# Prologue of a decoder layer: row scale folded into the turning matmul, small loads on a second queue, h built in halves inside the mixer's block

### What does this kernel compute?

```python
def rms_norm(x, w):
    y = xf * lax.rsqrt(jnp.mean(xf * xf, axis=-1, keepdims=True) + NORM_EPS)
    return (y * w.astype(jnp.float32)).astype(x.dtype)

ada = (jax.nn.silu(c) @ w_ada + b_ada)[:, None, :]
sh1, sc1, g1, sh2, sc2, g2 = jnp.split(ada, 6, axis=-1)
h = rms_norm(x, norm1_w) * (1 + sc1) + sh1
proj = h @ w_in
...
```

### What does the change do?

- `x` is loaded first, before everything else, on SyncE's queue; the rows of the convolution states follow, and then the four `w_ada` slots. The small vectors, `wab` and the two rows of parameters are issued by ScalarE on its own queue.
- The mean square of each row is taken on the untransposed `x` by three ScalarE squares of 1024 elements with an accumulator; Sqrt and a reciprocal give one factor for a row. The eight matmuls against ones, Ln, Exp and the big product of `x` and `rstd` are gone.
- The factor goes into a diagonal matrix (`diag`), and the matmul that turns `x` uses it in place of the identity, so that it comes out scaled. The result is kept in `oT`.
- The products with `w_ada`, their turning, and the making of `h` move out of the prologue's block to the head of the mixer's. The `w_ada` slots come in the order shift half 0, scale half 0, shift half 1, scale half 1, and `h` is made in two halves of four chunks, the first one after two slots. The `wab` product waits for each chunk of `h` by itself.
- The first four `w_in` slots are issued from the mixer's block.
- Semaphore counts in later stages are adapted to the new numbers of increments.

```diff
-ADA1 = [("ada", n * HALF) for n in range(4)]
+ADA1 = [("ada", n * HALF) for n in (0, 2, 1, 3)]
...
+    @block.sync
+    def _(sp):
+        for tau in range(2):
+            sp.dma_start(xrow[:, tau, :], t["x_prompt"][0, P * tau:P * tau + P, :]).then_inc(ld_x, 16)
+        sp.dma_start(xrow[0:64, 2, :], t["x_sample"].rearrange("s t d -> (s t) d")).then_inc(ld_x, 16)
+        sp.dma_start(gstrow[:], t["state_gdn_conv"][0].rearrange("s j c -> (s j) c")).then_inc(ld_s, 16)
+        sp.dma_start(sstrow[:], t["state_sc_conv"][0].rearrange("s j c -> (s j) c")).then_inc(ld_s, 16)
+        for i in range(RING1):
+            load_slot(sp, i)
...
+    @block.scalar
+    def _(act):
+        rows = lambda a: a.rearrange("a (c p) -> (a c) p", p=P)
+        act.dma_start(crow[0:1, :], t["c_prompt"]).then_inc(ld_c, 16)
...
+        act.dma_start(vrow2[24:72, :], rows(t["b_ada"])).then_inc(ld_v, 16)
+        act.wait_ge(ld_x, 48)
+        for tau, (t0, n) in enumerate(TILE):
+            if tau:
+                act.wait_ge(power_s, tau)
+            nc.scalar.activation(squares[0:n, :], xrow[0:n, tau, :], ACT.Square, scale=D ** -0.5,
+                                 accum_out=power[0:n, tau:tau + 1]).then_inc(power_s, 1)
+        act.wait_ge(eps_s, 1)
+        nc.scalar.activation(power[:, 0:2], power[:, 0:2], ACT.Sqrt)
+        nc.scalar.activation(power[0:64, 2:3], power[0:64, 2:3], ACT.Sqrt).then_inc(root_s, 1)
+        act.wait_ge(ld_c, 32)
+        nc.scalar.activation(crow[:], crow[:], ACT.Silu).then_inc(silu_c, 1)
+        act.dma_start(wab[:], t["w_in"][0][:, C_AB:C_AB + STRIP].rearrange("(c p) n -> p c n", p=P)).then_inc(ld_w, 16)
+        act.dma_start(par[:, 0, :], t["gdn_a_log"].to_broadcast([P, H])).then_inc(ld_w, 16)
+        act.dma_start(par[:, 1, :], t["gdn_dt_bias"].to_broadcast([P, H])).then_inc(ld_w, 16)
+        for c in range(NC):
+            act.wait_ge(x_t, c + 1)
+            nc.scalar.activation(xT[:, c, :], ps[:, 3 + c % 4, 0:T], ACT.Copy).then_inc(x_s, 1)
+
+    @block.tensor
+    def _(pe):
+        pe.wait_ge(k_ident, 1)
+        pe.wait_ge(ld_v, 7 * 16)
+        nc.tensor.transpose(ps[:, 0, 0:121], vrow1[:], ident[0:121, 0:121])
+        nc.tensor.transpose(ps[:, 0, 121:193], vrow2[:], ident[0:72, 0:72]).then_inc(vec_t, 1)
+        for c in range(NC):
+            if c >= 4:
+                pe.wait_ge(x_s, c - 3)
+            for tau, (t0, n) in enumerate(TILE):
+                pe.wait_ge(diag_s, tau + 1)
+                last = nc.tensor.matmul(ps[:, 3 + c % 4, t0:t0 + n], xrow[0:n, tau, P * c:P * c + P], diag[0:n, tau, 0:n],
+                                        start=True, stop=True)
+            last.then_inc(x_t, 1)
+            if c == 3:
+                pe.wait_ge(silu_c, 1)
+                for k in range(NC):
+                    last = nc.tensor.transpose(ps[:, 0, 256 + NSEQ * k:256 + NSEQ * k + NSEQ],
+                                               crow[:, P * k:P * k + P], ident[0:NSEQ, 0:NSEQ])
+                last.then_inc(vec_t, 1)
+        pe.wait_ge(ld_s, 32)
...
+    @block.vector
+    def _(dve):
+        dve.wait_ge(power_s, NTILE)
+        nc.vector.tensor_scalar(power[:, 0:2], power[:, 0:2], EPS, None, ALU.add)
+        nc.vector.tensor_scalar(power[0:64, 2:3], power[0:64, 2:3], EPS, None, ALU.add).then_inc(eps_s, 1)
+        dve.wait_ge(root_s, 1)
+        nc.vector.reciprocal(power[:, 0:2], power[:, 0:2])
+        order.link(dve, nc.vector.reciprocal(power[0:64, 2:3], power[0:64, 2:3]))
+        dve.wait_ge(k_ident, 1)
+        for tau, (t0, n) in enumerate(TILE):
+            nc.vector.tensor_scalar(diag[0:n, tau, :], ident[0:n, :], power[0:n, tau:tau + 1], None, ALU.mult).then_inc(diag_s, 1)
...
 # in mixer()
     @block.sync
     def _(sp):
-        for i in range(8, S_GB):
+        for i in range(RING1, S_GB):
...
     @block.scalar
+        for i in range(RING1):
+            act.wait_ge(ada_t, i + 1)
+            if i >= 2:
+                act.wait_ge(adaT_t, i - 1)
+            nc.scalar.activation(qb[:, i % 2, :], ps[:, FIRST_BANK + i % 2, :], ACT.Copy).then_inc(first_s, 1)
...
     @block.tensor
+        def turn_first(i):
+            pe.wait_ge(first_s, i + 1)
+            for j in range(4):
+                n = SLOTS[i][1] // P + j
+                last = nc.tensor.matmul(ps[:, TURN_BANK + i // 2, NSEQ * n:NSEQ * n + NSEQ], qb[:, i % 2, P * j:P * j + P], gather4[:, 0:NSEQ],
+                                        start=True, stop=True)
+            last.then_inc(adaT_t, 1)
+
+        for i in range(RING1):
+            wait_slot(pe, i)
+            if i >= 2:
+                pe.wait_ge(first_s, i - 1)
+            for k in range(NC):
+                strip = STRIP * (k % NSTRIP)
+                last = nc.tensor.matmul(ps[strip:strip + STRIP, FIRST_BANK + i % 2, :], cT[:, k, :], ring[:, place(i), k, :],
+                                        start=k < NSTRIP, stop=k >= NC - NSTRIP)
+            last.then_inc(ada_t, 1)
+            if i >= 1:
+                turn_first(i - 1)
+        turn_first(RING1 - 1)
         pe.wait_ge(ld_w, 48)
         for k in range(NC):
+            pe.wait_ge(hT_s, k + 1)
             strip = STRIP * (k % NSTRIP)
...
     @block.vector
+        for x in range(2):
+            mine = slice(4 * x, 4 * x + 4)
+            dve.wait_ge(adaT_t, 2 * x + 2)
+            link(nc.vector.tensor_tensor(by_pair(adaT[:, 0:16, :])[:, :, mine, :],
+                                         by_pair(ps[:, TURN_BANK + x, 0:16 * NSEQ].rearrange("p (c s) -> p c s", s=NSEQ))[:, :, mine, :],
+                                         by_pair(bada[:, 0:16].unsqueeze(2).to_broadcast([P, 16, NSEQ]))[:, :, mine, :], ALU.add))
+            link(nc.vector.scalar_tensor_tensor(out=A_SC1[:, mine, :], in0=A_SC1[:, mine, :], scalar=1.0,
+                                                in1=n1w[:, mine].unsqueeze(2).to_broadcast([P, 4, NSEQ]), op0=ALU.add, op1=ALU.mult))
...
+            link(nc.vector.tensor_tensor(by_seq(hT), by_seq(oT), spread_seq(A_SC1), ALU.mult))
+            nc.vector.tensor_tensor(by_seq(hT), by_seq(hT), spread_seq(A_SH1), ALU.add)
+            for c in range(4 * x, 4 * x + 4):
+                nc.vector.tensor_scalar(hT[:, c, 0:SEQ], oT[:, c, 0:SEQ], A_SC1[:, c, 0:1], A_SH1[:, c, 0:1],
+                                        ALU.mult, ALU.add).then_inc(hT_s, 1)
```

More of the change, by code:

```diff
@@ L179, in build @@
         bada = vecs[:, 145:193]
-        A_SH1, A_SC1 = adaT[:, 0:8, :], adaT[:, 8:16, :]
         w_in = t["w_in"][0]
@@ L428, in build @@
                 tails = sb("tails", [P, 3 * NC, TAILS], z_and_o)
+                xT = oT
+                with ExitStack() as st:
+                    prologue(nc, t, st, sb, sem, ident, ones, causal, scausal, sblock, ssame, vecs, xT, cT, gather4, gst, sst, wab, par,
+                             order, norm, load_slot)
                 with ExitStack() as st:
@@ L431, in build @@
                           bada, adaT, hT, cT, gather4, gst, wab, par, states, oT, zT, tails, gbuf, order, load_slot, wait_slot, scw,
-                          sst, short)
+                          sst, short, n1w)
                 with ExitStack() as st:
@@ L436, in build, with prologue, _ @@
         experts(nc, t, sb, sem, ring, ext, ident, ones, causal, vecs, adaT, x2T, yacc, brow, rstd2, wr, br, order, norm, raw_full, load_piece, spans)
+def prologue(nc, t, st, sb, sem, ident, ones, causal, scausal, sblock, ssame, vecs, xT, cT, gather4, gst, sst, wab, par, order,
+             norm, load_slot):
+    ps = st.enter_context(nc.psum_tensor("ps_pro", [P, 8, 512], F32))
+    xrow = sb("xrow", [P, NTILE, D], st)
+    crow = sb("crow", [NSEQ, D], st)
+    vrow1 = sb("vrow1", [121, P], st)
+    vrow2 = sb("vrow2", [72, P], st)
+    gstrow = sb("gstrow", [3 * NS, QKV], st)
+    sstrow = sb("sstrow", [2 * NS, D], st)
+    squares = sb("squares", [P, D], st)
+    power = sb("row_power", [P, NTILE], st)
+    diag = sb("row_scale", [P, NTILE, P], st)
+    ld_c, ld_v, ld_x, ld_s, ld_w = (sem(f"ld_{n}") for n in "cvxsw")
+    k_ones, k_ident, k_masks = sem("k_ones"), sem("k_ident"), sem("k_masks")
+    silu_c, vec_t, c_sb, st_t = sem("silu_c"), sem("vec_t"), sem("c_sb"), sem("st_t")
+    x_t, x_s = sem("x_t"), sem("x_s")
+    power_s, _, eps_s, root_s, diag_s = norm
+    block = st.enter_context(nc.Block())
+    @block.sync
[7 more added lines that the diff above has]
+            load_slot(sp, i)
+    @block.gpsimd
+    def _(pool):
+        nc.gpsimd.memset(ones[:], 1.0).then_inc(k_ones, 1)
+        nc.gpsimd.memset(ident[:], 0.0).then_inc(k_ones, 1)
+        nc.gpsimd.memset(causal[:], 1.0).then_inc(k_ones, 1)
+        nc.gpsimd.memset(sblock[:], 1.0).then_inc(k_ones, 1)
+        nc.gpsimd.memset(cT[:], 0.0).then_inc(k_ones, 1)
+        pool.wait_ge(k_ones, 4)
+        nc.gpsimd.affine_select(out=ident[:], in_=ident[:], compare_op=ALU.not_equal, fill=1.0,
```

(73 more changed lines are left out.)

179 lines of the change are left out of this document (1 added, 178 removed).

### What does the profiler show before the change?

The page is one execution under the profiler, slowest core; times in us unless marked ns, Lnnn a source line. Parts: engine busy times, 40 slices in busy tenths (PEclk is TensorE's granted clock), DMA queues, the critical chain, the costliest instruction groups (busy, mean ns, idle before and its releaser), DMA issues.

```text
span 1743.3 us, 27226 instructions
## 1 busy us (share of the span) xinstructions
PE 1547.4 (89%) x10145; PEld 888.9 (51%) x10146; DVE 763.1 (44%) x1546; ACT 370.0 (21%) x760; POOL 110.8 (6%) x203
## 2 busy tenths in 40 slices
PE   6998898998899999758899898898998999899996
PEld 3675684786566676437434343343343343444444
DVE  2454332335450002474526446346264364454546
ACT  3224112111222100212212212122022121121213
POOL 0211120211000600100000000000000000000000
PEclk9998999999799899879899999999999999999998
DMA  9471208213058234236999999999999999999995
GB/s 312 169 236 51 97 1 308 79 50 109 1 177 293 83 137 153 97 138 245 408 377 426 425 426 424 426 424 425 425 415 425 420 426 425 415 424 421 426 425 210
DMA packets 115091, 494.70 MB, mean 284 GB/s; under 512 B 9947, under 2 KB 27548, under 8 KB 65831
## 3 DMA queue, kind: packets, MB, share of 16 engines
q1 hardware_dynamic: 115034, 493.92, 70.8%
HBM read 487.45 MB, written 6.43 MB: 283 GB/s over the span
## 4 chain that ended last, share of the span: by engine, by line
PE 38%; DVE 7%; DMA 6%; issue 4%; ACT 2%; DVEq 1%; ACTq 0%; SPq 0%
PE ps_moe L1995 26%; DMA ring<-in_w_down 5%; PE ps_moe L1972 5%; DVE hid L2223 2%; PE ps_moe L2055 2%; PE ps_moe L1629 2%; DVE h2h L2189 2%; DMA ext<-in_w_gate 1%; PE ps_moe L2015 1%; PE ps_moe L1941 1%; PE ps_moe L2011 1%; DVE hid L2226 1%; DVE work L2198 1%; ACT h2h L1894 1%; PE ps_moe L2046 1%
## 5 line engine op out<-in xcount | busy, mean ns | idle before, releaser
L772 PE MATMUL ps_mix<-hT,ring 128*128 128x320 f32 x896 | 261.6, 448 | 10.2 <-ACT cbuf L679 6.7
L772 PEld LDWEIGHTS ps_mix<-hT,ring 128*128 128x128 f32 x896 | 174.2, 197 | 88.6 <-issue 12.7
L1995 PE MATMUL ps_moe<-ring,hT_moe 128*64 128x512 f32 x672 | 155.6, 621 | 3.2 <-ACT hT_moe L1911 3.2
L1995 PE MATMUL ps_moe<-ext,xg 128*64 128x512 f32 x672 | 151.6, 609 | 3.6 <-issue 3.4
L1995 PE MATMUL ps_moe<-ring,xg 128*64 128x512 f32 x672 | 147.1, 594 | 0.0
L2223 DVE TENSOR_SCALAR hid<-ps_moe 128x256 f32<-128x256 f32 (+1 forms) x96 | 48.8, 508 | 144.7 <-PE ps_moe L1941 109.6
L1995 PEld LDWEIGHTS ps_moe<-ring,hT_moe 128*64 128x64 f32 x672 | 54.1, 144 | 97.0 <-issue 96.6
L1972 PE MATMUL ps_moe<-ring,hT_moe 128*32 128x256 f32 x1216 | 80.6, 409 | 25.3 <-DMA ring<-in_w_down 15.7
L1995 PEld LDWEIGHTS ps_moe<-ext,xg 128*64 128x64 f32 x672 | 48.8, 141 | 96.7 <-issue 95.9
L2198 DVE TENSOR_TENSOR work<-work,ps_moe 128x640 f32<-128x640 f32 x124 | 96.0, 815 | 1.1
L1995 PEld LDWEIGHTS ps_moe<-ring,xg 128*64 128x64 f32 x672 | 47.1, 137 | 91.0 <-issue 91.0
(11 more groups left out here) (412 smaller groups left out, 2124.1 us busy)
## 6 DMA issues: line engine op xcount, KB each, us to landing
ext<-in_w_gate SPq DMA_DIRECT2D x128, 1024.0 KB, 16.3
ring<-in_w_up SPq DMA_DIRECT2D x128, 1024.0 KB, 16.9
ring<-in_w_down SPq DMA_DIRECT2D x128, 1024.0 KB, 15.0
ring<-in_w_in SPq DMA_DIRECT2D x18, 2048.0 KB, 8.8
ring<-in_w_ada SPq DMA_DIRECT2D x12, 2048.0 KB, 11.2
ext<-in_state_gdn_rec SPq DMA_DIRECT2D x8, 512.0 KB, 6.9
out_rec_sample<-ext SPq DMA_DIRECT2D x8, 512.0 KB, 6.1
ring<-in_w_branch_b SPq DMA_DIRECT2D x2, 2048.0 KB, 8.4
```

The costliest lines, as they stand in the source:

```text
L772: last = nc.tensor.matmul(out, ring[:, place(i), k, P * j:P * j + P], rhs[:, k, :], start=k == 0, stop=k == NC - 1)
L1995: ends = [nc.tensor.matmul(ps[MID * a:MID * a + MID, bank + blk, :], lhs(blk, c), w[:, k, HALF * a:HALF * a + HALF], start=c == 0 and not ...
```

### How fast was the old version?

| what | value |
|---|---|
| time, median of 3 runs | 1738.71 us (1735.91 to 1741.01) |
| span of the profiled execution | 1743.3 us |
| TensorE busy, share of the span | 1547.4 us, 89% |
| VectorE / ScalarE / GpSimd busy | 763.1 / 370.0 / 110.8 us |
| HBM traffic over the span | 283 GB/s |
| TensorE busy in 0 to 50 us of the span, in stretches of 10 us | 1.50, 8.90, 9.88, 9.10, 5.28 us |
| TensorE busy in 50 to 120 us | all of it |
| granted clock of TensorE, same five stretches | 1.00, 1.00, 1.00, 0.90, 0.58 |
| longest waits of TensorE before 130 us | 5.4 us on the load of `b_ada`, 4.7 us on its own sequencer at the block's end, 4.1 us on the load of `x_sample` |
| one table load of ScalarE | 1.28 us |

### What was expected?

TensorE's gapless projection was taken as the bound, so only its start counted: 3 us lost before the w_ada products, 7 us gained behind, first chunk at about 43 us, saving 4.3 us. Forecast 1734.4 us, range 1729.5 to 1739.5.

### What happened to the run time?

Change in run time: +0.25%.

The changed kernel takes 1741.47 us (median of 20 runs, 1736.90 to 1747.08), the kernel before 1736.67 us (median of 20 runs, 1733.18 to 1746.58). The ratio is 1.0025 with a 95% interval of 1.0015 to 1.0035: slower by about 4.3 us, where 4.3 us faster was forecast. The profiled execution has a span of 1740.8 us against 1743.3, so a single execution says little about the whole; the stretches ahead of the projection say where the change acts.

What follows compares the result with a forecast made beforehand.

Steps and rivals of the forecast that it cites:

- Where TensorE's work starts to matter: Mixer projection: from its first chunk, 47.43 us before, TensorE runs without a gap to 120 us; only that start counts.
- Start of the turns: Prologue: x there at about 7.7 us, then squares, table load and small work; first turn at about 13.7, before 11.10.
- the price of TensorE's turns: Prologue: the eight turns of x, those of c and of the conv states, some 11 us together, end at about 25.
- Copies and the meeting of the blocks: End of prologue: PSUM copies 1 us, meeting 1.9 us; first w_ada product at about 28 against 25.16, loss 3 us.
- The w_ada products: Mixer: four products and turns, 12.2 us before, end at about 39.3, or 1 to 1.5 us later if TensorE's clock falls.
- The gain behind them: Mixer, before the first projection chunk: 10.1 us becomes half of h (2.7) and last wab blocks (0.4), gain 7 us.
- The way named to the other side: ScalarE's three loads block it ahead of its copies (5 us), with a low clock in the w_ada products: 1742 us.

### Why was the prediction wrong?

The forecast was 4.3 us faster, at 1734.4 us, counted from the 1738.71 us of three executions; against the kernel before, the changed one became 4.3 us slower by the ratio of 1.0025 and 4.8 us by the medians, at 1741.47 us, outside the range of 1729.5 to 1739.5.

**The main cause.** The new norm turns x with ordinary float32 matmuls against a diagonal matrix, which take nearly twice as long as the transposes of before, and it took away the matmuls among which TensorE's clock had risen, so that all the turns ran at half the clock. They kept TensorE busy for 14.3 us where the transposes had taken 6.7, and everything behind them waits. With the norm alone undone, the whole kernel took 0.9999 (0.9982 to 1.0017) of the time of before, where the changed kernel takes 1.0025 (1.0015 to 1.0035). In that run the small loads of ScalarE had delayed x; with them kept from doing so, the w_ada products started at 31.25 us in place of 34.95, and the first chunk of the projection at 47.31 us in place of 52.78, the level of the kernel before (47.43). So of the 5.35 us by which the start of the projection moved, the norm has at least 3.70, and all of it if the sooner rise of the clock behind that point (1.77 us) is its doing too.

**Where TensorE's work starts to matter: right.** The forecast said that the projection of the mixer runs without a gap, so that its start is what counts. In the traces the delay was carried, at 5.5 us, through 200 us of the mixer. A difference that shows later in the two profiled executions comes from a low-clock stretch at 285 to 312 us that fell on other instructions.

**Start of the turns: 13.7 us forecast, 14.90 measured.** x was there at 9.1 us, not at 7.7: its last load took 7.4 us from issue, 6.1 before. The three squares, the table load and the small operations took 5.7 us together, as much as the forecast's terms for them add up to; 7.7 and these terms give 13.4 us and not 13.7.

**The step that failed: the price of TensorE's turns.** The forecast gave the eight turns of x, the turns of c and those of the convolution states some 11 us together, by their durations in the earlier trace, and they took 18.7 us (14.90 to 33.59). Of the 9.8 us between the 43 us forecast for the projection and the 52.78 measured, this term has 7.4 to 7.7. The turns of c and of the states cost about what was said; the turns of x took 14.3 us of TensorE in place of 6.7. Two things were missing.

- *Form.* The three transposes of a chunk took 0.93 us before. An ordinary float32 matmul against a diagonal matrix leaves two records in the trace for each tile where a transpose leaves one, and a chunk took 1.77 us at the same slow clock. With transposes put back in its place, all waits kept and the scale left out, the eight turns took 7.45 us instead of 14.3, the w_ada products started 7.2 us earlier and the projection 7.5 us. The Trainium skill, "TensorE: Matmul & The Clock Gate", Terms, gives transpose mode as four times faster for FP32; in these rows the ratio is 1.9.
- *Clock.* Before, the sums of squares were matmuls of 128x128 against 320 columns. They cost 0.8 to 1.4 us each and looked like pure overhead, but the clock doubled among them at about 20.9 us, and the later turns and the w_ada products ran at 2.4 GHz. The change removed them, and TensorE stayed at 1.2 GHz through 15 us of turns without a gap and on until about 41 us, well into the w_ada products. With one unused 320-column matmul behind each chunk, the clock rose 5 to 6 us after the first turn, a chunk of turns took 0.97 us from then on, and the w_ada products started 1.2 us *earlier*, in spite of the added work. With TensorE kept on unused 512-column matmuls until the factors were ready, four chunks of turns took 4.08 us instead of 7.14, the w_ada products started 8.0 us earlier and the projection 7.85 us, 2.5 us ahead of the kernel before. The Trainium skill, the same page, Part 1, puts it as "the default state is throttled, and activity releases the throttle"; these dense matmuls agree with that, while the 15 us of turns before the w_ada products released nothing.

The gains for form and clock overlap and don't add up. A further cost was counted by the forecast but could have been avoided: the turns of the states, which had stood beside VectorE's making of h, now stand in the path. Put where TensorE waits for the factors instead, they let the w_ada products start 4.0 us earlier and the projection 5.9 us, of which 1.8 us come from when the clock rose.

**Copies and the meeting of the blocks: 3 us forecast, 1.36 measured.** The forecast took the 1.9 us from VectorE's end at 43.21 us to TensorE's next work as the price of the meeting. In that trace SyncE was still issuing a load until 44.68 us; after it TensorE went on in 0.46 us, and in the changed kernel, 0.30 us after the last copy.

**The w_ada products: 1 to 1.5 us for a low clock allowed, 2.65 us measured** for the first two slots (6.29 us against 3.64). The reason given, a fall of the clock in the gap of the meeting, isn't what happened, since the clock had not risen yet. About 1 us came back, as forecast, because no slot was waited for any more: the stage took 13.85 us against 12.18.

**The gain behind them: right, 7 us forecast and 6.11 us measured** (10.09 to 3.98 us). Making h by halves in the mixer's block does what it promised, with some 1.5 us of the gain from SyncE's issue that no longer holds up the end of the block. Half of h and the last `wab` blocks took 3.98 us with the handshakes, and not 3.1.

**The way named to the other side: not it.** The forecast named ScalarE's three loads ahead of its copies as the danger. They did not block it; it copied the first chunk at 16.78 us, as soon as silu was done, and then waited for TensorE 1.3 us at most copies. The low clock named beside it was there, but it was expected in the w_ada products alone and not in the turns. That the time came near the 1742 us of this way is luck.

**What stays open.** With dense matmuls up to the turns the projection started 2.5 us earlier than before, yet whole executions came out at 1.0017 (0.9993 to 1.0040) of it. Executions of one kernel spread by 6 to 18 us, mostly with the mean granted clock (in 31 executions of the kernel before, 0.9 us for 0.001 of clock, correlation -0.78), so the experiments' ratios carry 0.2% either way. The reverse shows too: with the norm undone and x late, the projection started 3.2 us later than before, and the time was 0.9999. In the traces the first matmul of the expert stage started at 724.2 us with the dense matmuls, 731.9 us before and 733.8 us in the changed kernel, so nothing had taken the gain until there in that one execution. The stage itself took from 1003.7 to 1011.4 us in the eight traces with the same number of TensorE records in it. Whether something in it takes part of the gain regularly isn't settled, and what the earlier start is worth in time isn't shown.

### What carries over to other kernels?

Price a matmul by its form and by the clock at which it will run, not by a similar instruction's duration: folding a scale into a transpose makes an ordinary float32 matmul of it, here 1.77 against 0.93 us a chunk. Before taking dense matmuls out of a stretch that starts from idle, look at when the clock rises in the trace and which instructions ran just before; if the removed ones did that, the whole stretch behind them can get slower. Unused dense work in a wait can bring the next stage forward (7.85 us at the start of the projection here), but only if no gap follows: with 4 us between it and the turns, the turns were as slow as without it and the kernel took 1.0041 of the time of before. And when stages are regrouped, list what ran in another engine's shadow: it comes out of the shadow into the path. Before giving a wait at the end of a block a price, look for the engine that ended last, with its queue of loads included.

### What did the runs show of the hardware that was not expected?

- **A removed cost that paid for the clock.** Turns of 128 columns without a gap for 15 us (14.90 to 30.0 us) left TensorE at its lower level; with eight 320-column matmuls between them it rose 5 to 6 us after the first turn. In the run with dense matmuls up to the turns, the high level held through 8 us of turns.
- **The clock doesn't rise at a fixed time.** The same 512-column matmuls, begun at 1.94 and 1.95 us, saw the rate double at about 7.7 us in one execution and at 5.4 us in the other. The sums of squares, begun 2 us apart, saw it double at 20.9 us in the kernel before and at about 20.6 us with the norm undone. A difference of 1 or 2 us between two traces can come from this alone.
- **The clock in the records starts at 1.00.** Until the first change that an execution has on record the windows read 1.00, also where a chunk of turns took exactly as long as in a run whose windows read 0.50. The Trainium skill, "TensorE: Matmul & The Clock Gate", Seeing it yourself, warns that the clock's events in a trace have been seen to be unreliable; the durations of one instruction form tell it here.
- **Small loads on a second queue are not free.** With `wab` (128 KB) and two broadcasts issued at 5 us on ScalarE's queue, x was there at 11.17 us; issued behind x, at 8.94 us. And the last small vector, `b_ada`, was waited for until 12.5 us on ScalarE's queue beside the large loads, where SyncE's queue ahead of them had delivered it at 5.4 us.
